# Transposed inputs from the host, and a row factor applied at eviction, in a one-core decoder layer

**Trace summary.** How to read it: one execution, slowest core, us unless ns; L and a number is a source line. 1 busy time by engine, 2 the same in 40 slices (tenths; PEclk the granted TensorE clock), 3 DMA queues, 4 the chain that set the end, 5 groups by cost and what they waited for, 6 DMA issues and landing times.

```text
span 1161.8 us, 17802 instructions
## 1 busy us (share of the span) xinstructions
PE 1080.4 (93%) x6390; PEld 926.8 (80%) x6391; DVE 687.4 (59%) x1079; ACT 516.4 (44%) x920; POOL 179.3 (15%) x343
## 2 busy tenths in 40 slices
PE   4999999999799999973999999989999999999996
PEld 3777789988577678863889999878989999978884
DVE  4332264640757666626579854979976546485663
ACT  3543323331321112124279754968866544464442
POOL 2501101000014112120000000000000000045642
PEclk9999999999899999995899999999999999999998
DMA  8311140112411246236759956999995567053431
GB/s 255 96 54 39 37 148 1 40 38 73 127 48 50 73 144 214 81 120 212 252 195 379 370 190 222 339 370 370 366 380 179 192 235 272 37 181 109 165 120 41
DMA packets 128820, 197.88 MB, mean 170 GB/s; under 512 B 8999, under 2 KB 96627, under 8 KB 128774
## 3 DMA queue, kind: packets, MB, share of 16 engines
q1 hardware_dynamic: 117162, 162.22, 41.6%
q0 software_dynamic: 6512, 21.77, 5.3%
q10 hardware_dynamic: 5100, 13.26, 2.9%
HBM read 162.78 MB, written 34.45 MB: 170 GB/s over the span
## 4 chain that ended last, share of the span: by engine, by line
PE 57%; DVE 8%; DMA 4%; issue 3%; ACT 1%; DVEq 0%; POOL 0%; SPq 0%; ACTq 0%; POOLq 0%; another core or an unknown queue 0%
PE bank L577 12%; PE bank L579 12%; PE bank L578 12%; PE bank L571 4%; PE bank L822 3%; DVE w_lo L1491 3%; DMA raw_gu<-in_w_up 3%; PE bank L824 3%; PE bank L823 3%; PE bank L565 2%; PE bank L798 1%; PE bank L765 1%; PE bank L864 1%; DMA xg<-m_rows,index_u 1%; PE bank L784 1%
## 5 line engine op out<-in xcount | busy, mean ns | idle before, releaser
L577 PE MATMUL bank<-w_hi,xh 128*128 128x256 f32 x768 | 220.5, 287 | 2.7 <-DVE xl L1040 2.7
L578 PE MATMUL bank<-w_lo,xh 128*128 128x256 f32 x768 | 218.4, 284 | 0.0
L579 PE MATMUL bank<-w_hi,xl 128*128 128x256 f32 x768 | 218.4, 284 | 0.0
L1491 DVE SCALAR_TENSOR_TENSOR w_lo<-raw_gu,cols,w_hi 128x512 fp32r<-128x512 f32 x264 | 177.8, 745 | 11.4 <-ACT w_hi L1911 9.8
L1911 ACT ACTIVATE w_hi<-raw_gu,cols 128x512 fp32r<-128x512 f32 x264 | 165.5, 715 | 32.6 <-PE bank L579 16.4
L577 PEld LDWEIGHTS bank<-w_hi,xh 128*128 128x128 f32 x768 | 148.4, 193 | 4.1 <-issue 3.1
L578 PEld LDWEIGHTS bank<-w_lo,xh 128*128 128x128 f32 x768 | 148.5, 193 | 0.8
L579 PEld LDWEIGHTS bank<-w_hi,xl 128*128 128x128 f32 x768 | 148.4, 193 | 0.0
L601 PE MATMUL bank<-slot_hi,aT_hi 128*128 128x512 f32 (+1 forms) x216 | 86.9, 402 | 0.0
L603 PE MATMUL bank<-slot_hi,aT_lo 128*128 128x512 f32 (+1 forms) x216 | 85.6, 396 | 0.0
L602 PE MATMUL bank<-slot_lo,aT_hi 128*128 128x512 f32 (+1 forms) x216 | 85.4, 395 | 0.0
(11 more groups left out here) (355 smaller groups left out, 2167.0 us busy)
## 6 DMA issues: line engine op xcount, KB each, us to landing
raw_gu<-in_w_gate SPq DMA_DIRECT2D x32, 1024.0 KB, 7.6
raw_gu<-in_w_up SPq DMA_DIRECT2D x32, 1024.0 KB, 10.2
raw_d<-in_w_down SPq DMA_DIRECT2D x16, 2048.0 KB, 12.3
y_rows<-yb ACTq DMA_DIRECT2D x24, 512.0 KB, 6.3
raw_w<-in_w_in SPq DMA_DIRECT2D x20, 512.0 KB, 6.7
xst<-in_x_prompt SPq DMA_DIRECT2D x8, 512.0 KB, 3.6
raw_o<-in_w_out SPq DMA_DIRECT2D x8, 512.0 KB, 3.4
xt_h<-in_x_prompt SPq DMA_DIRECT2D x8, 512.0 KB, 3.6
```

The lines of the kernel that those rows point to most:

```text
L577: nc.tensor.matmul(out, lh(k), rh(k), start=(k == 0), stop=False)
L578: nc.tensor.matmul(out, lh(k), rl(k), start=False, stop=False)
L579: last = nc.tensor.matmul(out, ll(k), rh(k), start=False, stop=(k == (K or len(ks)) - 1))
L1491: ins = V.scalar_tensor_tensor(out=gu_lo[:, k, :, cols_], in0=raw_gu[q // KC][:, k, :, :], scalar=gain(e, k), in1=gu_hi[:, k, :, cols_].bi ...
```

**Timings so far.**

- median of 3 executions: 1162.28 us
- lowest, highest: 1161.87, 1163.85 us
- profiled execution: 1163.71 us, with a span of 1161.8 us
- mean granted clock of PE: 0.969 of full speed
- busy in the span: PE, DVE, ACT, POOL: 1080.4, 687.4, 516.4, 179.3 us

**Computes.**

```python
a = rms_norm(h, norm_mix)
proj = a @ w_in
z, xbc, dt_raw, uv = jnp.split(proj, [D_SSD, D_SSD + CONV_DIM, D_SSD + CONV_DIM + SSD_HEADS], axis=-1)
xbc_ext = jnp.concatenate([conv_state.astype(xbc.dtype), xbc], axis=1)
xbc_c = jax.nn.silu(causal_depthwise_conv(xbc_ext, conv_w, conv_b))
xs, bs, cs = jnp.split(xbc_c, [D_SSD, D_SSD + SSD_GROUPS * D_STATE], axis=-1)
dt = jax.nn.softplus(dt_raw.astype(jnp.float32) + dt_bias.astype(jnp.float32))
...
y_ssd, new_ssm = ssd_scan(xs_h, dt, a_neg, ..., ssm_state)
...
uv = jax.nn.gelu(uv, approximate=False)
u, v = jnp.split(uv, 2, axis=-1)
...
h = h + jnp.concatenate([y_ssd, y_gm], axis=-1) @ w_out
h = h + hierarchical_moe(rms_norm(h, norm_ffn), ...)
```

**Change tried.** The host passes, beside the old inputs, x as [tile, 128 partitions, 8, 128 rows], the small rows as one [128, 76] array of columns, the convolution state, w_spatial and the sample states transposed. All transposes of them in the kernel go. x is loaded twice, raw and transposed for the products (xr) and by rows for the sum of squares (xst). aT is now split from raw x, so the factor rx is applied where products leave the banks: as ACT's scale for u, v and z, by DVE for the conv chunks and dt. For the chunks, whose rows lie along the free dimension, rx is stored to DRAM (r_rows) and loaded back as a broadcast row (rxb); `conv_evict` moves from ACT to DVE. The first two u blocks are made together, slice by slice; four banks rotate instead of two. The cut diff, by engine:

```diff
 # SP
+            def xt_load(t):
+                if t >= 3:
+                    sp.wait_ge(s("aT_ready"), t - 2)
+                sp.dma_start(xr[t % 3][:, :, 0:rows(t)], i["x_sample_t"] if t == NT else i["x_prompt_t"][t]).then_inc(s(f"xr{t % 3}_loaded"), 16)
             def x_load(t):
                 if t >= 3:
-                    sp.wait_ge(s("xt_done"), t - 2)
+                    sp.wait_ge(s("ssx_ready"), t - 2)
...
+            xt_load(0)
+            w_load(0, 0)
+            xt_load(1)
+            for part in range(1, 4):
+                w_load(0, part)
             x_load(0)
-            for part in range(4):
-                w_load(0, part)
-            for t in (1, 2, 3):
-                x_load(t)
+            xt_load(2)
+            x_load(1)
+            xt_load(3)
+            x_load(2)
+            xt_load(4)
+            x_load(3)
+            sp.dma_start(wsT, i["w_spatial_t"]).then_inc(s("ws_loaded"), 16)
+            sp.dma_start(conv_old, i["state_conv_t"]).then_inc(s("conv_loaded"), 16)
+            for j, src in enumerate((i["dt_bias"], i["a_log"], i["d_skip"])):
+                sp.dma_start(heads3[:, j, :], ...).then_inc(s("heads_loaded"), 16)
...
             for part in range(4):
                 w_load(1, part)
+            for t in range(5, TILES):
+                xt_load(t)
+                x_load(t - 1)
+            x_load(NT)
...
             for part in range(4):
                 w_load(2, part)
+            sp.wait_ge(s("rx_ready"), TILES)
+            sp.dma_start(r_rows[0, 0:SEQ].rearrange("(t p) -> p t", p=P), rx[:, 0:NT], ...).then_inc(s("r_stored"), 16)
+            sp.dma_start(r_rows[0, SEQ:].rearrange("(p o) -> p o", o=1), rx[0:S, NT:], ...).then_inc(s("r_stored"), 16)
...
             sp.dma_start(g_rows[0:SEQ, :].rearrange("(t p) n -> p t n", p=P), u_sb).then_inc(s("g_stored"), 16)
+            sp.wait_ge(s("r_stored"), 32)
+            sp.wait_ge(s("g_stored"), 16)
+            sp.dma_start(rxb, r_rows.partition_broadcast(P).rearrange("q o n -> q (o n)")).then_inc(s("rxb_loaded"), 16)
             for part in range(4):
                 w_load(4, part)
...
+            sp.dma_start(s_tr, i["state_ssm_t"]).then_inc(s("s_tr_loaded"), 16)
 # PE
-            nc.tensor.transpose(bank[7][:, 0:NROWS], rowsT, ident[0:NROWS, 0:NROWS]).then_inc(s("consts_turned"), 1)
-            def x_transposes(t):
...
-                if m >= 2:
-                    pe.wait_ge(s("proj_ready"), m - 1)
+                if m >= 4:
+                    pe.wait_ge(s("proj_ready"), m - 3)
...
+            for k in range(KC):
+                pe.wait_ge(s("a_split"), k + 1)
+                for t in range(2):
+                    if k == 0:
+                        pe.wait_ge(s("aT_ready"), t + 1)
+                    nc.tensor.matmul(bank[2 + t][:, :], aT_hi[:, k, span(t)], slot_hi[0][:, k, :], start=(k == 0), stop=False)
+                    nc.tensor.matmul(bank[2 + t][:, :], aT_hi[:, k, span(t)], slot_lo[0][:, k, :], start=False, stop=False)
+                    last = nc.tensor.matmul(bank[2 + t][:, :], aT_lo[:, k, span(t)], slot_hi[0][:, k, :], start=False, stop=(k == KC - 1))
...
-            def s_transposes(b):
...
 # DVE
+                dve.wait_ge(s("aTh_ready"), t + 1)
+                lo(aT_lo[:, :, span(t)], xr[t % 3][:, :, 0:rows(t)], aT_hi[:, :, span(t)]).then_inc(s("aT_ready"), 1)
...
+            x_low(0)
+            for k in range(2):
                 a_split(0, k)
-            x_low(0)
-            for k in range(4, KC):
+            x_low(1)
+            for k in range(2, KC):
                 a_split(0, k)
...
+            def conv_evict(q):
+                dst = convin[q % 2]
+                if q == 0:
+                    dve.wait_ge(s("gs_stored"), 16)
+                    dve.wait_ge(s("out_stored"), 16)
+                    dve.wait_ge(s("rxb_loaded"), 16)
...
+                for piece in range(3):
+                    dve.wait_ge(s("chunk_done"), 3 * q + piece + 1)
...
+                    own.did(V.tensor_tensor(dst[:, OLD + piece * PIECE:OLD + piece * PIECE + w], src[:, 0:w],
+                                            rxb[:, piece * PIECE:piece * PIECE + w], ALU.mult))
...
+            dve.wait_ge(s("rx_ready"), TILES)
+            conv_evict(0)
             dt_chain()
...
             for q in range(CC):
                 conv(q)
+                own.restart()
+                if q + 1 < CC:
+                    conv_evict(q + 1)
 # ACT
+            act.dma_start(cols[:, :], i["cols_t"]).then_inc(s("cols_loaded"), 16)
...
+                act.wait_ge(s(f"xr{t % 3}_loaded"), 16 * (t // 3 + 1))
+                A.activation(aT_hi[:, :, span(t)], xr[t % 3][:, :, 0:rows(t)], ACT.Copy).then_inc(s("aTh_ready"), 1)
...
-                A.activation(dst, bank[2 + m % 2][0:T, :], ACT.Gelu).then_inc(s("proj_ready"), 1)
+                if m < TILES:
+                    act.wait_ge(s("rx_ready"), t + 1)
+                A.activation(dst, bank[(2 + m) % 4][0:T, :], ACT.Gelu, scale=rx[0:T, t:t + 1]).then_inc(s("proj_ready"), 1)
...
+            x_high(0)
+            act.wait_ge(s("cols_loaded"), 16)
+            for k in range(2):
+                a_high(0, k)
+            x_high(1)
+            for k in range(2, KC):
+                a_high(0, k)
             x_square(0)
+            x_high(2)
+            x_square(1)
             for t in range(TILES):
                 gelu(t)
+                if t + 3 < TILES:
+                    x_high(t + 3)
                 if t + 2 < TILES:
-                    x_high(t + 2)
-                if t + 3 < TILES:
-                    x_square(t + 3)
+                    x_square(t + 2)
...
-            def s_evict(b):
```

More of the change, by code:

```diff
@@ L164, in build @@
         gm_row = placed("gm_row", G1, GM)
[L165 to L168, removed]
+        xr = [v(placed(f"xr{n}", V1 + KB4 * n, D), "p (k t) -> p k t", k=KC) for n in range(3)]
         wsn = placed("wsn", V1 + 7 * KB2, GMH * S)[0:S, :]
@@ L398, in _ @@
             sp.dma_start(bias_r[:, NG:], i["b_router_expert"].partition_broadcast(P).rearrange("q o n -> q (o n)")).then_inc(s("small_loaded"), 16)
-            for t in range(4, TILES):
-                x_load(t)
             for part in range(4):
                 w_load(2, part)
+            sp.wait_ge(s("rx_ready"), TILES)
+            sp.dma_start(r_rows[0, 0:SEQ].rearrange("(t p) -> p t", p=P), rx[:, 0:NT], allow_slow_non_contiguous=True).then_inc(s("r_stored"), 16)
+            sp.dma_start(r_rows[0, SEQ:].rearrange("(p o) -> p o", o=1), rx[0:S, NT:], allow_slow_non_contiguous=True).then_inc(s("r_stored"), 16)
             sp.wait_ge(s("vn_ready"), 1)
@@ L612, in uv @@
                     pe.wait_ge(s("aT_ready"), t + 1)
[L613 to L630, removed]
+                rows_product(bank[(2 + m) % 4], t, block, m == TILES).then_inc(s("proj_done"), 1)
+            for k in range(KC):
[6 more added lines that the diff above has]
+                    last = nc.tensor.matmul(bank[2 + t][:, :], aT_lo[:, k, span(t)], slot_hi[0][:, k, :], start=False, stop=(k == KC - 1))
+                    if k == KC - 1:
+                        last.then_inc(s("proj_done"), 1)
+            for m in range(2, 2 * TILES):
                 uv(m)
-            pe.wait_ge(s("consts_ready"), 7)
+            pe.wait_ge(s("consts_ready"), 5)
             for n in range(3):
@@ L1056, in o_split @@
                 ins.then_inc(s("a_split"), 1)
-            def x_scale(t):
-                T = rows(t)
-                dve.wait_ge(s("rx_ready"), t + 1)
-                V.tensor_scalar(xst[t % 3][0:T, :], xst[t % 3][0:T, :], rx[0:T, t:t + 1], None, ALU.mult).then_inc(s("xn_ready"), 1)
             def x_low(t):
-                T = rows(t)
-                part = lambda b: bank[b].rearrange("p (c t) -> p c t", c=4)[:, :, 0:T]
-                dve.wait_ge(s("aTh_ready"), 2 * t + 1)
-                own.did(lo(aT_lo[:, 0:4, span(t)], part(0), aT_hi[:, 0:4, span(t)]))
-                dve.wait_ge(s("aTh_ready"), 2 * t + 2)
-                own.wait()
-                lo(aT_lo[:, 4:8, span(t)], part(1), aT_hi[:, 4:8, span(t)]).then_inc(s("aT_ready"), 1)
@@ L1072, in _ @@
-            dve.wait_ge(s("consts_turned"), 1)
-            own.did(V.tensor_copy(cols[:, :], bank[7][:, 0:NROWS]))
-            own.wait()
+                dve.wait_ge(s("aTh_ready"), t + 1)
+                lo(aT_lo[:, :, span(t)], xr[t % 3][:, :, 0:rows(t)], aT_hi[:, :, span(t)]).then_inc(s("aT_ready"), 1)
             V.memset(bank[7][:, 2 * HEADS * NT:2 * HEADS * TILES], 0.0).then_inc(s("consts_ready"), 1)
-            dve.wait_ge(s("consts_ready"), 1)
-            x_scale(0)
-            for k in range(4):
+            dve.wait_ge(s("cols_loaded"), 16)
@@ L1689, in x_high @@
             def x_high(t):
-                T = rows(t)
-                act.wait_ge(s("xt_done"), t + 1)
-                for half in range(2):
```

(13 more changed lines are left out.)

192 lines of the change are left out of this document (70 added, 122 removed).

**After the run.** The edit saved 2.5% of the run time.

Changed kernel: 1136.7 us (median of 4 runs, 1134.0 to 1138.1) against 1163.1 us (4 runs) for the kernel before: ratio 0.9751, 95% interval 0.9723 to 0.9778. Two more sets of six runs gave medians of 1136.0 and 1137.2 us. The forecast was 1135.0 (1131 to 1143). The profiled execution took 1136.5 us with a span of 1134.7; the one before had 1161.8, so the span is 27.1 us shorter. The sum was 27.3.

The account below looks back on a forecast made before the run. The prediction took TensorE, busy 93% of the span, as the bound; 23.1 us before the v stretch plus 4.2 us at the sample states, 27.3 us off the 1162.28 median, gave 1135.0 us, range 1131 to 1143.

Parts of the forecast that it names:

- The start: First two u blocks: first product at 8.7 us, PE waiting for tile 1 until 10.65, blocks ending at 22.7.
- the bound that the text named: At the start: 19.7 us for the first two blocks if ACT's table load falls under the wait for the tile.
- The loss to the lower level: First two u blocks: PE begins at the low of its two clock levels, 1.75 us lost once.
- the low clock for both blocks: At the start: late weight parts keep PE's bursts at 1.2 GHz, up to 7.5 us lost, 1142.5; chance 0.11.
- the first rival: First two u blocks stay at 1.2 GHz, up to 7.5 us lost, 1142.5 us; chance 0.11.
- The u blocks: Seven blocks from 22.7 to 61.5 us without transposes or clock loss; v stretch starts 23.1 us sooner, start included.
- the third rival: Loads bound the u stretch: some 2 us cost, chance 0.05; below 160 GB/s, slower than before, chance 0.03.
- The conv chunks: Eight chunks, 12 us of PE each: evictions moved to DVE, which needs 8.2 us a chunk, 11 with splits; cost 0.
- The rxb chain: Before the first conv eviction: row-factor store, load, eviction and dt_chain end at 172.7, PE asks at 175.19; cover 2.5 us.
- the second rival: Conv chunks: row factor comes late, each us late costs PE a us; 1137, at worst 1140; chance 0.07.
- The sample states: PE's transposes of the states and ACT's eviction go: 4.2 us gained; direct load lands 12 us early.
- The sum: Whole kernel: 23.1 us up to the v stretch plus 4.2 us at the sample stage, 27.3 us gained.

Follow-up runs that it names:

- second and third trace: Traces of two repetitions of the changed kernel, nothing changed, each beside another kernel on the same chip: 1136.03 us (0.9761) and 1137.21 us (0.9777).
- the kernel with one extra load: Changed kernel with the row factors' broadcast load (rxb) done twice, one after the other, each awaited: 1146.0 us, a single time.

**Why the prediction was right.**

**The start** (forecast third block 22.7, measured 22.56) is right by two errors that cancel. The table load, which I had put behind the tile's landing, ran at 1.27 us under the wait for it, the bound that the text named: first product 8.0, not 8.7, tile 1 at 9.85, not 10.65. The loss to the lower level, forecast once at 1.75 us, was 22.56 - (9.85 + 45 x 0.231) = 2.3 us here, 1.2 and 2.0 in the second and third trace. It ended once PE worked on, so the low clock for both blocks did not come (it is the first rival; the text on the start calls it the second). In those two traces the errors do not cancel: the third block begins at 21.29 and 22.01, 1.4 and 0.7 us ahead of the forecast. What the forecast needed from the kernel before was only when its blocks began; its account of that start leaves out ACT's issues and PE's order, which the section on the experiments shows.

**The u blocks.** 38.9 us for seven, as forecast: 5.2 us of transposes and clock gone. Gelu 3 came at 37.25 (forecast 39), and even with two banks a Gelu cost no more than some 0.4 us. The loads were the thinner cover: tile 5's low part ended at 35.68 where 33.3 was forecast, for a block at 39.2. Its 10.3 MB landed at about 324 GB/s in the mean, not 350, but the large loads were not slower: slices of 1.5 us show 376 to 423 GB/s from 3 to 21 us, then 137 and 112 until 24. From 20 to 25 us 1316 of the 1760 packets are under 512 B, which points to the small loads that stand in SP's queue ahead of tile 5's and that the prediction put at nothing; that they are the cause was not tried. Cover 3.5 instead of 6 us, and less when the start is shorter; the third rival was nearer than its chance of 0.08 in all says: 3 MB more ahead of tile 5 made PE stand.

**The conv chunks.** DVE 63.56 / 8 = 7.9 us a chunk (forecast 8.2); doubling it cost nothing. The rxb chain was ready at 147.70 for a want at 152.09: cover 4.4, not 2.5. Three terms were sized too long: the store landed 7.1 us after its issue at 129.2 (8.3 taken), the eviction took 1.6 us (1.8) and dt_chain 5.5 (6.2); the load was right at 4.1 us. The price of the second rival, a us for a us, was too low: 6.07 us of standing cost 10.1.

**The sample states.** 3.8 us of 4.2; the wait on h_add is 0.40 us, not 0.2, and in this execution PE stands 1.4 us for cat, in the second trace 0.3. The load lands at 299.6, 13 us early, as forecast (12), though it takes 11 us.

**The sum** was 27.3 for the profiled execution and 27.1 came; 1136.4 forecast for it, 1136.5 measured. That this is met to 0.1 us is luck: the profiled times of the three traces run from 1133.7 to 1138.7 us. The forecast of 1135.0 hung on the median of three runs before, 1162.28; with the medians of the later sets, 1163.1 to 1164.8, the same sum gives 1135.8 to 1137.5.

**What to carry to other kernels.**

A row norm factor can wait for the eviction of the product, and that pays where the tensor engine stands at the start for squaring and scaling. Here the new start as a whole (factor deferred, constants by the host, another order) was worth some 16 us and the turning of the rows on the host some 8; before giving a gain at the start to one of several changes, read in the trace of before what each engine did until then. Where PE works without a gap, a removed transpose is worth its own time and an added one costs it; but price a stand above its length, since the products behind it run at the lower level for a while. Before moving work onto another engine or doubling loads, read each cover from the trace: doubling VectorE's evictions cost nothing, while 3 MB more of loads ahead of a tile stopped PE.

**What was not expected of the hardware.**

How long PE stays at the lower level at the start is not the same in each execution: 13, 8 and 12 products came 0.43 us apart in the three traces of the changed kernel, third blocks 22.56, 21.29 and 22.01. The Trainium skill, "TensorE: Matmul & The Clock Gate", section "What's actually happening", says that this number differs from run to run; the traces agree.

The granted clock reads 1.00 in the windows from 7.96 to 14.5 us above, though the products there are 0.43 us apart, as at the lower level; there the spacing must be read, not the row.

One stage behind the sample product ran at another granted clock in each execution, and with it the time moved by up to 10 us. From the sample product to the first expert product the three traces took 215.1, 213.7 and 218.6 us, the kernel with one extra load 224.1. A window of that stage, first of the changed kernel, then of the one with the extra load:

```profile
320.00:372.00 52.00, 51.15 (x273) 37.03 (x273) 37.47 (x57) 8.71 (x18) 15.45 (x18) 0.97 0.22 69
```

```profile
320.00:372.00 52.00, 51.15 (x238) 36.26 (x236) 33.22 (x53) 8.82 (x18) 15.45 (x18) 0.87 0.22 69
```

PE is as busy in both, but does 273 products in the one and 238 in the other. The second and third trace read 1.00 and 0.87 there; from 385 to 493 us the four read 0.98, 0.97, 1.00 and, with the extra load, 0.95. What sets it off was not tried. A single time of this kernel tells little under 1%; the stretch from the first conv product to the sample product agrees within 0.2 us in the three traces.
